# Second experts gather their 512 chosen rows once, and the routings, the block entry and the tail are reordered

## What was changed

- Second experts: the 512 chosen rows (256 tokens, two experts each) are gathered once, expert after expert, in four units of 128 during the first four pairs, instead of 16 gathers. For each pair VectorE copies two windows of 64 columns, each at an offset that it loads into a register, into one buffer. The scatter adds into x, and g2 is multiplied in as the down results leave.
- Routings: the raw x is turned, four banks deep, while its squares are summed; 1/rms is applied to the logits. The logits use column tiles of the array. Ranks are counted by comparison. The values of the gates are computed behind the first selection. The order of the first experts is computed by GpSimd.
- Entry of the second block: the context is normed and turned within the first experts; its half of the first forget gates is computed at their end. x is turned by matmuls with a diagonal matrix of 1/rms, so is the first norm of the kernel.
- Units of the second mixer: VectorE applies the weights of the next unit ahead of the current unit's end. Tail: no accumulator to scale and add; the final norm runs tile by tile.

```diff
+        s.dma_start(cx.rearrange("p (t n) -> p t n", t=NT), d["ctx_2"][0].rearrange("(t p) n -> p t n", p=P)).then_inc(*ctx_in.mark(n=16))
...
         freed = [up_mm.at("moe1", N_UNITS1 - 1 if r >= 12 else 5) for what, r in PLAN1[-RING_MOE:-RING]]
+        load(("ff", 0), freed.pop(0), columns2(O_FF))
         sync_spill(s, moe1)
-        load(("ff", 0), freed.pop(0), columns2(O_FF))
...
         s.wait_ge(*y_a.at("moe1", N_UNITS1 - 1))
-        s.dma_start(cx.rearrange("p (t n) -> p t n", t=NT), d["ctx_2"][0].rearrange("(t p) n -> p t n", p=P)).then_inc(*block2_in.mark("ctx", n=16))
         s.dma_start(brow[:, 0:1024], d["b_in_2"][0:1, O_HI:O_HI + 1024].broadcast_to([P, 1024])).then_inc(*block2_in.mark("b_hi", n=16))
         s.dma_start(brow[:, 1024:2048], d["b_in_2"][0:1, O_MV:O_MV + 1024].broadcast_to([P, 1024])).then_inc(*block2_in.mark("b_mv", n=16))
...
+        def turn_rows(tag, src, ready, by=None):
+            for k0 in range(0, KD, 4):
                 for t in range(NT):
-                    m = e.transpose(banks[b][:, t * P:(t + 1) * P], src[:, t * D + k * P:t * D + (k + 1) * P], ident)
-                m.then_inc(*turned.mark(tag, k))
-                bank_left[b] = [(channels_a if k % 2 else channels_v).at(tag, k)]
-        def wait_channels(tag):
-            e.wait_ge(*channels_v.at(tag, KD - 2))
-            e.wait_ge(*channels_a.at(tag, KD - 1))
+                    if k0 == 0:
+                        e.wait_ge(*ready[t])
+                    for k in range(k0, k0 + 4):
+                        b = turn_bank(tag, k)
+                        if t == 0:
+                            take_bank(b)
+                        rows_ = src[:, t * D + k * P:t * D + (k + 1) * P]
+                        if by is None:
+                            m = e.transpose(banks[b][:, t * P:(t + 1) * P], rows_, ident)
+                        else:
+                            m = e.matmul(banks[b][:, t * P:(t + 1) * P], rows_, by[:, t, :], start=True, stop=True)
...
-        def route(moe):
-            tag, nr = moe.tag, moe.nr
-            turn_channels(tag, moe.hx)
...
+        def route(moe, ready, between):
+            tag, ne = moe.tag, moe.ne
+            turn_rows(tag, x, ready)
+            pad = 32 if tag == "moe1" else 64
+            n_parts = P // pad
+            wv = moe.wr.rearrange("p (k n) -> p k n", k=KD)
             take_bank(0)
-            wv = moe.wr.rearrange("p (k n) -> p k n", k=KD)
+            for kk in range(KD // n_parts):
+                wait_channels(tag, range(kk * n_parts, (kk + 1) * n_parts))
+                for c in range(n_parts):
+                    k = kk * n_parts + c
+                    m = e.matmul(banks[0][c * pad:(c + 1) * pad, 0:T], wv[:, k, :], moe.hr[:, k, :], start=(kk == 0), stop=(kk == KD // n_parts - 1), tile_position=(0, c * pad))
+            m.then_inc(*route_mm.mark(tag, "parts"))
+            bank_left[0] = [routed.at(tag, "parts")]
+            e.wait_ge(*routed.at(tag, "parts"))
...
+            wait_channels("ctx")
+            first_forget_gates(0, CTX)
             scatter(N_UNITS1 - 2)
             down(N_UNITS1 - 1)
+            first_forget_gates(1, CTX)
             scatter(N_UNITS1 - 1)
-        route(moe1)
+            first_forget_gates(2, CTX)
+            first_forget_gates(3, CTX)
+        def first_forget_gates(j, part):
+            b = FIRST_FF[j]
+            e.wait_ge(*slot_in[SLOT_OF["ff", 0]].at("ff", 0))
+            if part == CTX:
+                take_bank(b)
+            h_ = h_c if part == CTX else h_l
+            for k in range(KD):
+                m = e.matmul(banks[b][:, part * T:(part + 1) * T], chunk("ff", 0)[:, k, j * P:(j + 1) * P], h_[:, k, :], start=(k == 0), stop=(k == KD - 1))
+            if part == LAT:
+                m.then_inc(*gla_mm.mark(0, "ff", j))
+                bank_left[b] = [gla_kneg.at(0, FWD, j)]
+        route(moe1, [x1.at(t, 1) for t in range(NT)], lambda: None)
         first_experts(moe1)
-        tensor_spill(e, moe1, bank_left)
-        e.wait_ge(*added.at("moe1", N_UNITS1 - 1, 3))
...
-        turn_channels("lat", xn2)
-        turn_channels("ctx", cn2)
+        tensor_spill(e, moe1, bank_left, lambda: [first_forget_gates(j, CTX) for j in range(HB)])
...
+            def gather(u, half):
+                if u >= ROWS2 // P:
+                    return
+                e.wait_ge(*selected.at("moe2", u))
+                if u == 0:
+                    e.wait_ge(*route_rows.at("moe2", NT - 1))
                 take_bank(5)
                 for kk in range(4):
                     k = half * 4 + kk
                     for t in range(NT):
-                        m = e.matmul(banks[5][:, kk * P:(kk + 1) * P], moe.hx[:, t * D + k * P:t * D + (k + 1) * P], moe.sel[q % 2][:, t, :], start=(t == 0), stop=(t == NT - 1))
-                m.then_inc(*gather_mm.mark("moe2", q, half))
-                bank_left[5] = [(gathered_a if half else gathered_v).at("moe2", q)]
+                        m = e.matmul(banks[5][:, kk * P:(kk + 1) * P], moe.hx[:, t * D + k * P:t * D + (k + 1) * P], moe.sel[u % 2][:, t, :], start=(t == 0), stop=(t == NT - 1))
+                m.then_inc(*gather_mm.mark("moe2", u, half))
+                bank_left[5] = [(gathered_a if half else gathered_v).at("moe2", u)]
             def turn_back(q):
...
             def gate_up(q):
-                e.wait_ge(*gathered_v.at("moe2", q))
-                e.wait_ge(*gathered_a.at("moe2", q))
+                e.wait_ge(*windowed.at(q))
...
+        def diagonals(tag, stat, dst):
             rstd((tag,), stat[:, 0:NT], stat[:, 0:NT], 1.0 / D, [squares.at(tag, NT - 1)])
             for t in range(NT):
-                e.tensor_scalar(tokens(dst, t), tokens(src, t), stat[:, t:t + 1], None, ALU.mult).then_inc(*normed.mark(tag, t))
+                i = e.tensor_scalar(dst[:, t, :], ident, stat[:, t:t + 1], None, ALU.mult)
+                i.then_inc(*(v_step.step() if t < NT - 1 else normed.mark(tag)))
...
+        def come_before(rank, values, lower, compare):
+            n_sets, n = values.shape[1:]
+            a, b = (values.unsqueeze(i).to_broadcast([P, n_sets, n, n]) for i in (3, 2))
+            larger, equal = compare[:, :, :, 0:n], compare[:, :, :, n:2 * n]
+            e.tensor_tensor(larger, b, a, ALU.is_gt).then_inc(*v_step.step())
+            step(e.tensor_tensor(equal, b, a, ALU.is_equal))
+            step(e.tensor_tensor(equal, equal, lower.rearrange("p (a b) -> p a b", a=n).unsqueeze(1).to_broadcast([P, n_sets, n, n]), ALU.mult))
+            step(e.tensor_reduce(rank, compare, AX, ALU.add))
...
+        def unit_weights(n_u):
+            qo, sb_ = ml_units[n_u][1], 2 + n_u % 2
...
+            if n_u + 1 < len(ml_units):
+                unit_weights(n_u + 1)
+            for dr in range(2):
+                row = 32 * dr + h
                 ob, dn = 4 + dr, den[:, 2 * n_u + dr, :]
                 e.wait_ge(*ml_abs.at(n_u, dr))
...
+                    return
...
+            def select_gated(q):
                 if q >= 2:
-                    e.wait_ge(*gather_mm.at("moe2", q - 2, 1))
...
-            def gather(q):
-                e.wait_ge(*gather_mm.at("moe2", q, 0))
-                if q >= 2:
-                    e.wait_ge(*up_mm.at("moe2", q - 2, 1))
+                for n_, (t, c) in enumerate([(t, c) for t in range(NT) for c in range(2)]):
+                    cs, ex_ = slice(c * SLOTS, (c + 1) * SLOTS), 2 * q + c
+                    i = e.tensor_scalar(moe.wsel[q % 2][:, t, cs], Call("iota")[:, 0:SLOTS], moe.slotid[:, t, ex_:ex_ + 1], moe.gates[:, t, ex_:ex_ + 1], ALU.is_equal, ALU.mult)
+                    i.then_inc(*(wselected.mark("moe2", q) if n_ == 3 else v_step.step()))
+            def gather(u):
+                if u >= ROWS2 // P:
+                    return
+                e.wait_ge(*gather_mm.at("moe2", u, 0))
                 for k in range(4):
-                    i = scaled(moe.hgp[q % 2][:, k, :], banks[5][:, k * P:(k + 1) * P], moe.scale(k), moe.shift(k))
-                    i.then_inc(*(v_step.step() if k < 3 else gathered_v.mark("moe2", q)))
+                    i = scaled(moe.chosen_rows[:, k, u * P:(u + 1) * P], banks[5][:, k * P:(k + 1) * P], moe.scale(k), moe.shift(k))
+                    i.then_inc(*(v_step.step() if k < 3 else gathered_v.mark("moe2", u)))
+            def window(q):
+                e.wait_ge(*gathered_v.at("moe2", min(q, ROWS2 // P - 1)))
+                e.wait_ge(*gathered_a.at("moe2", min(q, ROWS2 // P - 1)))
+                if q:
+                    e.wait_ge(*up_mm.at("moe2", q - 1, 1))
+                for c in range(2):
+                    ex_ = 2 * q + c
+                    at = e.value_load(moe.order[0:1, ex_:ex_ + 1].bitcast(I32), min_val=0, max_val=ROWS2)
+                    i = e.tensor_copy(moe.hgp[0][:, :, c * SLOTS:(c + 1) * SLOTS], moe.chosen_rows[:, :, bass.ds(at, SLOTS)])
+                    i.then_inc(*(windowed.mark(q) if c else v_step.step()))
```

(134 more changed lines are left out.)

531 lines of the change are left out of this document (285 added, 246 removed).

## What the kernel has to compute

```python
h = rms_norm(x, g)                               # second block: times (1 + sc) plus sh
pg = softmax(h @ wg + bg)                        # 4 groups; the best one
le = (h @ we + be) of the chosen group           # 4 or 8 experts; the best two
for e in range(N_EXPERTS):                       # 16, then 32
    act = silu(h @ w_gate[e]) * (h @ w_up[e]) * gates[:, e:e+1]
    y = y + act @ w_down[e]
x = x + y                                        # second block: x + g2 * y
# the second block begins with
h_lat = rms_norm(x, norm1_g) * (1 + sc1) + sh1
h_ctx = rms_norm(ctx, norm1_g) * (1 + csc1) + csh1   # ctx is an input
# and ends with
out = rms_norm(x, final_norm_g)
```

## Where the time went without the edit

| | before |
|---|---|
| time, median of 3 | 1540.66 us (1537.95 to 1541.11) |
| time of the profiled execution | 1541.8 us |
| its span | 1540.0 us |
| TensorE matmul busy | 1397.5 us (91%) |
| VectorE busy | 496.9 us (32%) |
| ScalarE busy | 280.1 us (18%) |
| bytes moved by DMA | 353.57 MB, mean 230 GB/s |
| granted TensorE clock, mean | 0.957 |
| gate, up and down weights of the second experts | 96 loads of 2048 KB |
| DMA rate in slices 29 to 38 of 40 (38.5 us each) | 422 to 427 GB/s, then 320 |
| DMA rate in slice 40, the last | 28 GB/s |

### One profiled run, no edit

The page is one execution under the profiler, slowest core; times in us unless marked ns, Lnnn a source line. Parts: engine busy times, 40 slices in busy tenths (PEclk is TensorE's granted clock), DMA queues, the critical chain, the costliest instruction groups (busy, mean ns, idle before and its releaser), DMA issues.

```text
span 1540.0 us, 15582 instructions
## 1 busy us (share of the span) xinstructions
PE 1397.5 (91%) x6278; PEld 797.0 (52%) x6278; DVE 496.9 (32%) x1100; ACT 280.1 (18%) x589; POOL 120.7 (8%) x95
## 2 busy tenths in 40 slices
PE   6988858995999999999999899958999999999995
PEld 5744435422466647775467778543444443443341
DVE  1844253323127234527411222141222222122124
ACT  2222111103121212123022320011111111111111
POOL 0400000000235124420000000000000000000000
PEclk9998879996999999999999999958999999999998
DMA  9827066896130213023112333365999999999970
GB/s 392 300 109 322 0 279 267 366 419 255 54 109 1 110 55 109 1 110 109 55 60 104 109 110 126 147 272 230 422 425 427 423 426 426 427 426 425 425 320 28
DMA packets 27627, 353.57 MB, mean 230 GB/s; under 512 B 3324, under 2 KB 3964, under 8 KB 5280
## 3 DMA queue, kind: packets, MB, share of 16 engines
q1 hardware_dynamic: 27552, 352.52, 56.0%
HBM read 351.46 MB, written 1.05 MB: 229 GB/s over the span
## 4 chain that ended last, share of the span: by engine, by line
PE 87%; DVE 7%; ACT 2%; issue 2%; DMA 1%; SPq 0%; DVEq 0%; ACTq 0%
PE bank L749 19%; PE bank L1397 15%; PE bank L1419 7%; PE bank L755 6%; PE bank L1301 5%; PE bank L1373 4%; PE bank L1140 4%; PE bank L1033 3%; PE bank L1431 2%; PE bank L1005 2%; PE bank L956 2%; PE bank L1147 2%; PE bank L1175 2%; PE bank L1289 2%; DVE zone L1706 2%
## 5 line engine op out<-in xcount | busy, mean ns | idle before, releaser
L749 PE MATMUL bank<-zone,ring 128*128 128x256 f32 (+1 forms) x960 | 282.4, 456 | 1.6 <-ACT zone L2150 1.0
L749 PEld LDWEIGHTS bank<-zone,ring 128*128 128x128 f32 x960 | 184.7, 193 | 97.8 <-issue 78.4
L1397 PE MATMUL bank<-ring,zone 128*64 128x512 f32 x544 | 121.0, 601 | 0.0
L1397 PE MATMUL bank<-zone 128*64 128x512 f32 x480 | 105.2, 594 | 0.0
L755 PE MATMUL bank<-ring,zone 128*128 128x512 f32 x224 | 100.1, 608 | 0.0
L1301 PE MATMUL bank<-zone,ring 128*128 128x256 f32 x384 | 84.2, 379 | 0.0
L2086 DVE TENSOR_TENSOR zone<-zone,bank 128x512 f32<-128x512 f32 x16 | 11.0, 689 | 207.9 <-PE bank L1397 207.9
L1397 PEld LDWEIGHTS bank<-ring,zone 128*64 128x64 f32 x544 | 38.6, 139 | 75.6 <-issue 75.6
L1301 PEld LDWEIGHTS bank<-zone,ring 128*128 128x128 f32 x384 | 72.4, 190 | 9.6
L1373 PE MATMUL bank<-zone 128*128 128x128 f32 x512 | 66.3, 285 | 6.7 <-DVE zone L1706 4.7
L755 PEld LDWEIGHTS bank<-ring,zone 128*128 128x128 f32 x224 | 43.3, 195 | 54.5 <-issue 54.5
(11 more groups left out here) (368 smaller groups left out, 1620.6 us busy)
## 6 DMA issues: line engine op xcount, KB each, us to landing
ring<-w_in_dram SPq DMA_DIRECT2D x24, 2048.0 KB, 8.5
ring<-w_gate_dram SPq DMA_DIRECT2D x18, 2048.0 KB, 11.5
zone<-w_down_dram SPq DMA_DIRECT2D x18, 2048.0 KB, 16.9
ring<-w_up_dram SPq DMA_DIRECT2D x16, 2048.0 KB, 13.9
zone<-w_up_dram SPq DMA_DIRECT2D x16, 2048.0 KB, 15.7
zone<-w_gate_dram SPq DMA_DIRECT2D x14, 2048.0 KB, 11.8
ring<-w_down_dram SPq DMA_DIRECT2D x14, 2048.0 KB, 16.5
ring<-w_gate_up_dram SPq DMA_DIRECT2D x10, 2048.0 KB, 11.6
```

Source lines behind the costliest of these rows:

```text
L749: m = e.matmul(banks[b][:, 0:n], w[:, k, j * P:(j + 1) * P], rhs(k), start=(k == 0), stop=(k == KD - 1))
L1397: m = e.matmul(banks[n][cs, :], moe.hgp[q % 2][:, k, cs], w[c][:, k, :], start=(k == 0), stop=(k == KD - 1), tile_position=(0, c * SLOTS))
```

## Expected

The prediction took DMA to bound the second experts at the old pace, with TensorE using up its lead. Gains of 28 + 18 + 20 + 8 = 74 us gave 1467 us, range 1446 to 1493.

## Measured

Change in run time: -3.5%.

The changed kernel takes 1485.47 us (median of 4 runs, 1483.19 to 1491.79) against 1540.88 us; the ratio is 0.9651, with a 95% interval of 0.9619 to 0.9683. The profiled execution has a span of 1483.2 us, 56.8 less than the 1540.0 of before.

The account below looks back on a forecast made before the run.

Parts of the forecast that it names:

- The prediction's reading: Second experts: a pair's six loads need 29.5 us, so DMA binds at the old pace and TensorE uses up its lead.
- the second experts: Second experts and tail: behind the last load only down, one scatter and shortened final norm remain, some 20 us; 28 us gained.
- The entry of the second block: Entry of 26 us: context's norm, turning and late load leave, half the forget gates fills part of the rest; 18 us gained.
- The first routing: From 175.39, ahead of the first experts: same steps as the second routing; 10 us gained.
- The start of the kernel: Start of the kernel: worth 3 us.
- The second routing: From the end of x to the first gate matmul, 41 us (1003.79 to 1044.97): 10 us gained.
- The units of the second mixer: Units of the second mixer: worth 5 us.
- The feared way to a slower end: Second experts: register load and copies hold TensorE up 9 us a pair, 144 us, about 1610 us; chance of slower 0.04.

## Afterwards

### Why the prediction was right in direction and range, and 18 us too low

The forecast was 1467 us, in 1446 to 1493; measured were 1485.47. Its sum of gains was 74 us, and the profiled spans differ by 56.8. That it missed by only 18 us is in part luck: four of its terms were 30 us too high together, and two were 13 us too low.

**The main cause of the outcome.** The kernel is faster by 40 us because TensorE waits less ahead of the second experts: 15.1 us come from the second routing, 13.1 from the second mixer, about 8 from the entry of the second block and 4.6 from the first routing, while the first block's mixer ends 1 us later. Another 11 us come from the end, as what follows the last scatter, the final norm above all, got shorter (19.9 to 8.7 us): the accumulator is no longer scaled and added there, and the norm runs tile by tile. Gathering once is worth about 5 us in this kernel: with the twelve gathers that fell away made again on TensorE, their results unused, it took 1490.5 us. The runs show the share of the gathers and that of the mixer, each by putting it back alone; the shares of the two routings, of the entry as a whole and of the end are read from the two traces, and no run put them back. The gathers would be worth 44 if loads were lighter (1491.2 against 1447.2 us with the down loads halved), but DMA sets the pace there. The prediction's reading, that DMA would keep the old pace of the pairs and TensorE would use up its lead, held: six loads of 2.1 MB at 427 GB/s take 29.5 us, pairs ran at 25.5 us until the lead of eight slots was used up, and at 29.7 from then on. On the rate, the Trainium skill (HBM Reference, Specifications (TRN2)) says that a core streaming alone reaches about 425 GB/s, bounded by its 16 DMA engines; the slices of 422 to 428 GB/s in the second experts, before and after, agree.

**The step that failed most: the second experts, 28 us forecast, 16.7 measured.** The last landing was to leave down, one scatter and the final norm behind it, some 20 us. It left 26.7 (1456.5 to 1483.2). The loads end with the four down loads of the last two pairs, and TensorE finishes up of the last pair at 1445.7, only 11 us before these are in at 1456.5. Behind that up TensorE still has three scatters and two downs to do. The chain of waits of the kernel after (start, length, step) shows them, a scatter being 8 matmuls and a down 32, with no wait for a load between them:

```profile
1438.59 7.09 PE bank L1493 x32
...
1446.27 3.63 PE bank L1526 x8
1449.90 7.04 PE bank L1515 x32
...
1458.31 3.90 PE bank L1526 x8
1462.20 7.04 PE bank L1515 x32
...
1470.61 3.91 PE bank L1526 x8
```

From the end of that up to the end of the last scatter it took 28.8 us, no less than before (27.7), where the same steps stood in the same order. The end was set by TensorE's own order, not by the last load. Another 2.8 us is DMA that stood still near the start: four loads issued at 1014.9 and 1021.8 need some 20 us at 427 GB/s, and the next were issued at 1040.4: from 1036.0 on the DMA share was 0.05. The first pairs run late, as the first gate and up group took 16.9 us where later ones take 14; the granted clock was 0.73 from 990 to 1015 us. Before, the first group took 15.7 us, at 0.80 in its first 8.8 us, and the first slot came free 8.9 us after the first gate matmul; now it is 10.1. The 6.7 us at the end, these 2.8 and 1.2, and 0.6 by which the lead of before was shorter than forecast (47.4 us, not 48) make the 11.3 that are missing.

**The entry of the second block, 18 us forecast, about 8 measured.** The mechanism was right: before, 26.6 us lay between the last scatter and the first gate matmuls. After, it is 16.9, of which TensorE spends 6.9 on forget gates of the context, so that 10.0 remain. TensorE's timeline (start, length, operation, idle time before it and what ended it), first before:

```profile
351.38 3.89 PE L1066 MATMUL bank<-zone 128*128 128x512 f32 x8 [0.81 <-DVE zone L1797]
...
381.87 71.17 PE L749 MATMUL bank<-zone,ring 128*128 128x512 f32 x192 [0.96 <-ACT zone L2150]
```

then after:

```profile
364.98 3.79 PE L1131 MATMUL bank<-zone 128*128 128x512 f32 x8
...
385.70 14.05 PE L1172 MATMUL bank<-zone,ring 128*128 128x256 f32 x64 [0.97 <-ACT zone L2347]
```

But the forget gates that were moved into the first experts need weights whose slot comes free only when the last unit's gate matmuls end, and TensorE waited for them 8.4 us in front of a scatter and a down that could have run. With the two of their four parts that stood there put behind the last scatter as well, the kernel took 1471.7 us, 14 less; the first score matmul of the mixer then came 10.5 us earlier. The forecast took the work that moves ahead as free, and did not ask when its weights arrive.

**The first routing, 10 forecast, 4.6 measured.** Up to the first gather it gained what was hoped for and more: from the end of x 32.7 us before and 16.4 after. Then from that gather to the first gate matmul it takes 28.2 us instead of 16.5, as the context is turned in between (5.2 us), the clock is low, and TensorE waits 3.2 us in the middle of the first gather until VectorE writes its first half to SBUF; VectorE first works through the gate arithmetic, which in the kernel before stood ahead of the gather, and there this wait was 1.3 us. The windows of the kernel after (start:end, length, busy PE, PEld, DVE, ACT, POOL; clock, DMA share, GB/s), for the first gather, the turning and the second gather:

```profile
192.79:205.25 12.46, 7.98 (x34) 7.45 (x35) 8.15 (x39) 4.92 (x9) 0.00 (x0) 0.50 0.93 387
205.25:210.40 5.15, 4.87 (x17) 2.85 (x16) 0.00 (x0) 2.92 (x7) 0.00 (x0) 0.50 1.02 434
210.40:221.03 10.63, 7.43 (x36) 7.01 (x35) 3.84 (x16) 2.48 (x7) 0.00 (x0) 0.60 1.02 433
```

The granted clock is 0.50 to 0.60 over 28 us; before, the two gathers ran in 8.4 and 8.1 us at 0.76 and 1.00. Part of this is chance: in the profiles of the other five runs, whose program is the same up to here, the stage took 43.0 to 44.2 us, counted from the first turning of x, and 45.6 in this one. What each of the three costs was not measured by a run. The start of the kernel, given 3 us, gave none: the first projection begins 3.0 us earlier (18.77 to 15.78), and TensorE then waits 6.1 us for the modulation's weights. x is complete 1.0 us later than before.

**The second routing, 10 forecast, 15.1 measured**, from 41.2 to 26.1 us: raw rows are turned while the squares are summed, and most of the gate arithmetic stands behind the first selection. This was read from the traces only, so which of these steps gave how much stays open.

**The units of the second mixer, 5 forecast, 13.1 measured** over the whole stretch, 16.7 in the units (118.6 to 101.9 us). Of the difference, 1.6 went to a slower clock elsewhere in the stretch (it cost 3.3 us in this profile and 1.7 in that of before) and 1.9 to 16 matmuls of the second router, which the change puts into this stage. The forecast took VectorE's order for a detail. The 14.3 us that TensorE waited for VectorE stood as one line in its waits before, and with the order put back alone the kernel took 1503.6 us, 18 more. TensorE is busy throughout the units of the kernel after (101.9 of 101.9 us), and the whole wait was worth its length.

**The feared way to a slower end did not come.** It was that loading an offset into a register and copying a window, between two pairs, would hold TensorE up by 9 us a pair. A window copy took 0.43 us, two of them fit between two pairs, and only the first two pairs waited for them, 5.1 us in all.

### What to carry to other kernels

Where DMA and TensorE are both full, first take the bytes of one round over the measured rate: work that leaves TensorE there pays only once, through the slots loaded ahead, and behind the last load. Read the order of work after the last landing instruction by instruction; it is the floor of the tail. When work moves into an earlier stage, follow its weights back to the event that frees their slot: a wait holds up the matmuls that stand behind it in TensorE's program, as the 8.4 us in front of a scatter and a down that were ready show. Small waits that repeat in every unit of a stage bound by TensorE are worth their full sum.

### What the runs showed of the hardware

- A short wait in the stream costs more than its length at times. In late pairs of the changed kernel a group of 32 matmuls took 8.78 us behind waits of 2.57 and 2.29 us, and 7.09 behind one of 2.33; in the run with the forget gates put late a wait of 2.33 was followed by 8.78. The granted clock over a pair with 8.78 was 0.94, and 1.00 over one with 7.09. The Trainium skill (TensorE: Matmul & The Clock Gate, HAM oscillation — how this bites in real kernels) tells of a kernel in which waits of some 3 to 5 us for DMA let the clock gate fall back, so that the next matmuls start at the lower rate; the trace agrees with the fall, 8.78 us against 7.09, and here waits of 2.2 to 2.6 us were at times enough. It can have cost little here: the pairs took 29.7 us, and their loads need 29.5.
- The clock also fell where TensorE did not idle: from 700 to 722 us, in 5 us of 36-row matmuls and the start of the group behind them, it was 0.84 in three profiles of this code, that of the changed kernel among them, 0.92 in one and 1.00 in two, and the later steps shifted by up to 3.3 us. That is as large as some differences between kernels.
- A wait for weights can stand in the profile as "issue": 21.1 us of such waits before gate and up groups were gone when the down loads were halved.
- DMA ran at 422 to 428 GB/s whether TensorE waited for weights or not. Its rate and its busy share did not tell the two cases apart; the median landing did, 22.7 to 26.7 us instead of 11.5 to 16.9.
